# Table halves ahead of gate pieces, taps laid later, filler units moved by a quad

## The edit

Three edits. The input-table halves of a tile are formed ahead of its gate pieces and not behind them. `lay_taps(q - 1)`, which waits until the taps of the quad before are stored, goes in quads 1 to 14 to the end of the quad's ScalarE work, behind the evictions and `load_et`, ahead of `load_x`. The share of filler units in a batch's four quads goes from (1.6, 0.75, 0.75, 1) to (1, 1.6, 0.75, 0.75); by quad, the units are 2 2 1 2 3 1 1 2 2 2 1 1 3 2 1 1 before, and 2 2 1 2 1 3 1 2 1 3 1 1 2 3 1 1 after.

```diff
-        share = np.cumsum([0] + [(1.6, 0.75, 0.75, 1)[q % QB] if q >= QB else 1 for q in range(NQ - 1)] + [0])
+        share = np.cumsum([0] + [(1, 1.6, 0.75, 0.75)[q % QB] if q >= QB else 1 for q in range(NQ - 1)] + [0])
...
                     first_lane(q + 1)
-                    lay_taps(q - 1)
                     e_evict(q + 1, 1)
                 else:
                     own_states(q)
                     units_out(FILL_BEFORE[q], STRIP_AT[q])
-                    if q > 0:
+                    if q == NQ - 1:
                         lay_taps(q - 1)
...
                 if q + 3 < NQ:
                     load_et(q + 3)
+                if 0 < q < NQ - 1:
+                    lay_taps(q - 1)
                 if q in (0, 2):
                     load_x(q // 2 + 2)
...
                 w_lo(t, w_raw2, w_hi2, w_lo2)
+                for _ in range(halves_at.get(t, 0)):
+                    et_half_form(formed)
+                    formed += 1
                 for n in range(2 * (t - GATE_T0), 2 * (t - GATE_T0) + 2):
                     if 0 <= n < GATE_PIECES:
                         gate_piece(n)
-                for _ in range(halves_at.get(t, 0)):
-                    et_half_form(formed)
-                    formed += 1
```

## The program it belongs to

```python
def _layer(...):
    shift, scale, gate = jnp.split(jax.nn.silu(c) @ ada_w + ada_b, 3, axis=-1)
    h = _rmsnorm(x, norm_g) * (1.0 + scale[:, None]) + shift[:, None]
    ...
    uc_ssm = hc @ in_w[:, POOL_WIDTH:MIX_WIDTH]          # 256 context tokens
    hs_cf = _s5_scan(uc_ssm, ..., zeros_h, False)
    hs_cb = _s5_scan(uc_ssm, ..., zeros_h, True)
    proj = h @ in_w                                       # 1024 tokens, 2048 x 4096
    u_pool, u_ssm, z = ...                                # 1024, 1024, 2048 channels
    pool_out = _pool_mix(grid, pool_w, pool_scale, (1, 2))
    hs_f = _s5_scan(u_ssm, ..., hs_cf[:, -1], False)      # 64 groups x 64 complex states
    hs_b = _s5_scan(u_ssm, ..., hs_cb[:, 0], True)
    y = gelu(readout(hs_f) + readout(hs_b) + d_skip * u_ssm)
    y1, y2 = jnp.split(y @ glu_w + glu_b, 2, axis=-1)
    branch = jnp.concatenate([pool_out, y1 * sigmoid(y2)], -1) * silu(z)
    return x + gate[:, None] * (branch @ out_w)           # then the final RMSNorm
```

## Where the time went without the edit

| what | measured |
|---|---|
| median of 3 runs | 750.69 us |
| profiled execution, its own time | 745.84 us |
| its span (core 7, the slowest) | 744.0 us |
| spans of cores 0 to 6 | 733.8, 737.7, 732.8, 741.7, 728.0, 738.4, 735.6 us |
| TensorE / VectorE / ScalarE / GpSimd busy, core 7 | 80 / 63 / 32 / 38% |
| TensorE busy in 235 to 365 us, core 7 | 119.65 of 130 us |
| TensorE waits for the low halves (235 to 395 us) | 13.0 us in 10 waits |
| TensorE waits for entry states `G` (L761), core 7 | 8.7 us in 3 waits, longest 4.6 |
| TensorE waits for the weights of z units, cores 3 and 7 | 9.8 and 1.6 us |

### One profiled run, no edit

The page is one execution under the profiler, slowest core; times in us unless marked ns, Lnnn a source line. Parts: engine busy times, 40 slices in busy tenths (PEclk is TensorE's granted clock), DMA queues, the critical chain, the costliest instruction groups (busy, mean ns, idle before and its releaser), DMA issues.

```text
span 744.0 us, 12109 instructions; the slowest of 8 cores (728.0 to 744.0 us)
## 1 busy us (share of the span) xinstructions
PE 592.3 (80%) x4776; PEld 393.6 (53%) x4776; DVE 466.8 (63%) x727; ACT 238.6 (32%) x472; POOL 280.6 (38%) x425
## 2 busy tenths in 40 slices
PE   1644448788999889998898865969887878899994
PEld 0110115454688777777686534657556667454441
DVE  6989973673451256767793984897695898700104
ACT  2670352254582111101011213634263643410201
POOL 1001736737378511111224999957243142000000
PEclk9985559999999999999999997988998999999998
DMA  7989798998712678777869899965896984399971
GB/s 204 320 275 271 234 288 270 229 292 261 227 61 73 179 228 218 246 229 228 250 148 334 261 307 272 294 224 162 244 295 201 300 297 152 77 309 262 357 272 56
DMA packets 74963, 175.01 MB, mean 235 GB/s; under 512 B 8693, under 2 KB 29429, under 8 KB 74009
## 3 DMA queue, kind: packets, MB, share of 16 engines
q1 hardware_dynamic: 55194, 138.45, 62.3%
q10 hardware_dynamic: 14688, 20.39, 8.9%
q0 software_dynamic: 5024, 15.41, 5.9%
HBM read 152.12 MB, written 22.09 MB: 234 GB/s over the span
## 4 chain that ended last, share of the span: by engine, by line
PE 38%; DMA 33%; DVE 16%; issue 4%; SPq 4%; ACT 4%; ACTq 1%; DVEq 0%
DMA gate_w<-in_ada_gate 12%; DMA ada_buf<-in_ada_mod 7%; PE ps L683 6%; DMA x_in<-in_xT 4%; PE ps L671 4%; PE ps L514 4%; PE ps L720 4%; DMA X<-u_scr 4%; PE ps L515 3%; PE ps L516 3%; PE ps L636 3%; DVE x_in L1309 3%; PE ps L548 2%; PE ps L824 2%; PE ps L646 2%
## 5 line engine op out<-in xcount | busy, mean ns | idle before, releaser
L514 PE MATMUL ps<-h,w_hi 128*128 128x512 f32 (+1 forms) x384 | 144.1, 375 | 13.1 <-DVE w_lo L1292 13.0
L515 PE MATMUL ps<-h,w_hi 128*128 128x512 f32 (+1 forms) x384 | 139.4, 363 | 0.0
L516 PE MATMUL ps<-h,w_lo 128*128 128x512 f32 (+1 forms) x384 | 138.6, 361 | 0.0
L514 PEld LDWEIGHTS ps<-h,w_hi 128*128 128x128 f32 x384 | 74.0, 193 | 42.6 <-issue 21.9
L516 PEld LDWEIGHTS ps<-h,w_lo 128*128 128x128 f32 x384 | 73.9, 192 | 11.6
L515 PEld LDWEIGHTS ps<-h,w_hi 128*128 128x128 f32 x384 | 74.4, 194 | 10.7
L548 PE MATMUL ps<-ada_buf,cs 128*2 128x256 f32 x512 | 47.7, 472 | 40.6 <-DMA ada_buf<-in_ada_mod 34.9
L860 ACT ACTIVATE w_hi<-w_raw 128x512 fp32r<-128x512 f32 (+1 forms) x32 | 22.0, 689 | 152.6 <-DMA w_raw<-in_w_ssm 116.5
L720 PE MATMUL ps<-X,E 128*128 128x160 f32 x256 | 45.3, 339 | 22.0 <-issue 12.8
L636 PE MATMUL ps<-w,h_own 128*128 128x512 f32 x128 | 58.1, 595 | 1.6 <-DMA w<-in_w_z 1.6
L720 PEld LDWEIGHTS ps<-X,E 128*128 128x128 f32 x256 | 43.1, 221 | 27.7 <-issue 16.6
(11 more groups left out here) (272 smaller groups left out, 1109.0 us busy)
## 6 DMA issues: line engine op xcount, KB each, us to landing
ada_buf<-in_ada_mod SPq DMA_DIRECT2D x64, 512.0 KB, 6.9
gate_w<-in_ada_gate SPq DMA_DIRECT2D x32, 512.0 KB, 6.0
w<-in_w_z SPq DMA_DIRECT2D x32, 512.0 KB, 8.8
w<-in_out_w SPq DMA_DIRECT2D x32, 512.0 KB, 9.9
x_in<-in_xT SPq DMA_DIRECT2D x8, 1280.0 KB, 18.8
et_scr<-et_out POOLq DMA_DIRECT2D x32, 256.0 KB, 6.3
ET<-et_scr ACTq DMA_DIRECT2D x16, 512.0 KB, 9.9
w<-in_w_pool SPq DMA_DIRECT2D x16, 512.0 KB, 8.1
```

What stands on the lines that cost most here:

```text
L514: pe.matmul(dst, wh, ah, start=start, stop=False, skip_group_check=True)
L515: pe.matmul(dst, wh, al, start=False, stop=False, skip_group_check=True)
L516: return pe.matmul(dst, wl, ah, start=False, stop=stop, skip_group_check=True)
```

## Forecast, written ahead of the run

It named no single bound: 3.5 us from the projection, 2 us from the taps and 3 us from the moved units sum to 8.5 us, from 750.7 to about 742 us; with DMA contention 742.5 us, range 734 to 749.5.

## On the chip

Slower: a run takes 1.1% more time than it did.

| | before | changed kernel |
|---|---|---|
| median | 750.03 us (744.28 to 760.3, 4 runs) | 765.34 us (754.2 to 775.09, 4 runs) |
| ratio | 1 | 1.0107, 95% interval 1.0054 to 1.016 |
| profiled execution, its own time | 745.84 us | 757.72 us |
| spans of cores 0 to 7 | 733.8 737.7 732.8 741.7 728.0 738.4 735.6 744.0 | 730.7 747.9 742.1 755.9 748.3 755.7 749.6 741.5 |

The kernel became about 1% slower.

The account below looks back on a forecast made before the run.

Parts of the forecast that it names:

- The tap stall: Quads, before quad 3's states: ScalarE's queue stood 12.47 us for quad 1's taps on core 7; some 8 us back there.
- the price of the moved taps: Quads, taps laid at the quad's end: 2 us won for the slowest core, whose TensorE waits for weights stay.
- The strongest way to the other side: Quads: taps laid some 5 us later hold up three readouts, 3 x 3 us more than is won; 757 us.
- The table halves ahead of the gate pieces: SSM projection: low half of a weight tile comes up to 4.2 us earlier; 3.5 us gained at the stage's end.
- The units moved by a quad: Quads 8 to 10: scaling of pooling differences moves to quad 9, X load goes out earlier; 3 us won.
- The wait for entry states in quad 5: Quads: 4.60 us wait stays, as units between a batch's first states and its readout remain as many.

## Review

### Why the prediction was wrong

It forecast 742.5 us, 1.1% faster, and the kernel became 1.07% slower (0.54 to 1.6%).

**The main cause is the laying of the taps at the end of the even quads, directly ahead of the X load in the same DMA queue.** With that edit alone taken back out of the changed kernel, the ratio to the kernel before goes from 1.0107 to 0.9954; with that edit alone in the kernel before, it is 1.0247 (5.7 us of waits for the taps in quad 9 are part of that, which the changed kernel doesn't have). The time is lost where TensorE waits for X, the input tiles that the states are formed from (means of the eight cores here and below): 3.4 us before quad 8 and 2.5 us before quad 12, where it was 0.6 and 0.0 us, because the X load issued right behind the taps lands after 13.8 and 12.6 us and not after 10.8 and 9.0 us. With the X load issued first, all else as in the changed kernel, those waits are 0.9 and 0.3 us, but the readout of quad 9 then waits 3.5 us for its taps, and the ratio stays at 1.0046. With the taps late in odd quads alone, where no X load follows, the X waits are 0.1 and 0.0 us, the readout of quad 9 waits 0.4 us, and the kernel took 744.72 and 746.67 us beside a median of 746.68 us for the kernel before. That the even quads carry the loss follows from these kernels together; late taps in even quads alone were not run.

Against the changed kernel with the taps put back (220.5 us for the 15 steps from quad to quad), the changed kernel's quads take 9.2 us more: 5.3 us are the X waits before quads 8 and 12, 2.1 us the slower states right behind them, and 1.8 us are spread over the rest and stay without a cause. The Trainium skill says in "DMA: Bandwidth & Descriptors", section "Queues, rings and completion order", that on each DMA engine the descriptors of a ring are consumed in ring order. The X load for quad 8 landed after 13.8 us when issued behind the taps' read and after 11.6 us when issued ahead of it, which agrees.

**The tap stall, step by step.** The prediction read a 12.47 us stop of ScalarE for quad 1's taps on core 7, saw rightly that it would go, and counted 2 us for the slowest core because other cores wait for weights in that stretch. The stall went (the wait before quad 3's states fell from 1.6 to 0.0 us), but nothing was gained: quads 2 to 5 take 68.0 us and took 67.9 us before. The waits of that stretch point to weights as its bound. In the changed kernel quad 3 has 6.9 us of waits for them and 3.1 us for a table eviction; with the X load put first the eviction's wait is 0.2 us, the one for weights 9.6 us, and quads 2 to 5 take 67.9 us, the same. With the taps late in odd quads alone a stall of 7.4 us stands before quad 3's states, and quads 1 to 5 still take 83.1 us (83.3 us before; 82.8 to 84.0 us in all the kernels run here): the waits take each other's place, and the stretch ends at the same time. So the 2 us were counted for a stall that cost nothing.

**The step that failed** is the price of the moved taps, 2 us won and nothing lost at the new place: the prediction asked what the moved issue had stood ahead of, and not what it would now stand ahead of. The diff itself shows the answer: `load_x` is the next statement. Before, the taps' reads on both sides of the X load for quad 8 went out 6.3 us ahead of it and 4.4 us behind it, those around the X load for quad 12 4.0 us ahead and 6.1 us behind; now the read ahead goes out 0.7 us before either load. What the prediction put at nothing, the wait for X, measured 3.4 and 2.5 us before quads 8 and 12.

**The strongest way to the other side** was named as late taps holding up the three readouts, 757 us. The sum given for it, 3 x 3 us more than is won, makes 759.7 us from 750.7 and not 757. The edit was the right one, and that the amount came close is luck, because the mechanism was another: in the changed kernel no core waits for the taps in the readout. That wait appears where the share of the units stays as it was (5.7 us in quad 9 with the taps' edit alone, and 1.0 us, all on one core, with the table halves alone) or where X goes first (3.5 us).

**The table halves ahead of the gate pieces** were right in size: forecast 3.5 us, measured alone 0.9948 (0.9912 to 0.9985), about 3.9 us of 747.4 us, with TensorE's waits for low halves down from 10.6 to 7.1 us. In the one profile of the changed kernel less of it shows: these waits are 9.3 us, and the projection ends 0.8 us earlier. The low half was to come up to 4.2 us earlier; on core 3, at the tile that the prediction read, it came 0.4 us earlier, as the gate pieces ahead of it ended later.

**The units moved by a quad** were right in mechanism and wrong in size. The 4.1 us wait for X before quad 10 went to zero, since the X load no longer stands behind the scaling of the pooling differences. Counted as 3 us won, the edit measured 1.0019 (0.9983 to 1.0055) alone: quad 9 now asks for three units' weights in a row while the DMA engines are busy 98% of it (97% before), and waits 1.9 us for weights and 0.8 us for an eviction; quads 12 and 13 take 0.8 us more. The wait for entry states in quad 5 was to stay and fell, from 4.6 to 2.2 us with the units moved alone. Beside the late taps the same edit probably earned more than alone, as it freed ScalarE's queue in quad 8 and the 5.7 us wait for the taps is gone; no kernel has the other two edits without it.

So of the sum of 8.5 us, the 3.5 us came by the measurement of that edit alone, the 3 us were given back at once, and the 2 us of the taps turned into a loss of some 11 us (1.0107 against 0.9954, of 747 us).

### What to carry to other kernels

When a transfer's issue is moved to a later place, read both sides of the new place: what no longer waits behind it, and what transfer goes out right after it in the same queue and who reads that one next. Two transfers that two readers want at nearly the same time are best issued apart; here swapping them won back 0.6 of the 1.5% that the moved taps cost, and another reader waited. And a stall on one core is worth little if the others, at the same point, wait for a transfer that the edit does not touch.

### What was not expected of the hardware

**An issue can itself block.** In quad 3 the issue of the X load behind the taps took 1.7 to 6.2 us on the eight cores of the changed kernel, where it took at most 2.1 us before and where most X loads are issued in 0.4 to 0.6 us. Core 3, ScalarE and its queue:

```profile
447.77 0.81 ACTq L1024 DMA_DIRECT2D Mt<-tap_scr  x1
...
448.61 4.12 ACTq L925 DMA_DIRECT2D X<-u_scr  x1
452.83 0.60 ACT L956 ACTIVATE E<-ps 128x512 f32<-128x512 f32 x1 [4.24 <-issue]
```

The eviction behind it could not start, and TensorE stood 2.75 us for it. With X first that wait is 0.2 us in the mean of the cores (3.1 us in the changed kernel), though the same long times then fall on the issue of the next load of a table, ET (2.9 to 6.7 us), behind which less is waiting. With the taps late in odd quads alone it is the store of the taps in quad 2 whose issue takes 6.0 to 11.4 us. What in the queue makes the issue wait was not tried.

**Waiting costs twice.** After an X wait of 5.12 us the states of quad 8 ran 3.82 us, after 7.16 us in another kernel 3.84 us, where they take 2.34 us without a wait. Around those 3.82 us of core 3 the granted clock was 1.00 of full speed while TensorE stood idle (530.2 to 534.7 us), 0.51 over the next 3.4 us, in which the states began, and 1.00 again after 538.2 us. In quads 8 and 9 of the kernel with late taps alone the granted clock is 0.86 and 0.82 of full speed in the mean of the cores, against 0.98 and 0.93 before. Full speed is the upper of the clock's two levels, 2.4 GHz.
